# Three edits around the second attention branch: a Sigmoid table load, the order of values and scores, and one branch product

## The chip, the cores and the metric

The kernel runs on one core of a Trainium2 chip. The metric is device time in microseconds (us) of one execution. Times of the kernel before come from three executions; the profile is of one further execution.

## The reference

One decoder layer on 1024 tokens of width 1024. For this change only the first half matters:

```python
h = rms_norm(x, g_pre_mix) * (1 + scale_m) + shift_m
qa, ka, va, qb, kb, vb, f_logit, gate_logit = split(h @ w_in)
o_a = sliding_window_gqa_sinks(rope(qa), rope(ka), va, sinks)      # branch A, 8 heads
o_b = forgetting_attention(qb, kb, vb, log_sigmoid(f_logit + b_f)) # branch B, 8 heads, causal
gates = sigmoid(gate_logit)
merged = gates[0] * (o_a @ w_branch_a) + gates[1] * (o_b @ w_branch_b)
y = merged @ w_out
```

Branch B computes, for each head, scores of every query against all earlier keys plus a bias, a softmax over them, and the product of the probabilities with the values. A dense SwiGLU feed-forward layer follows, which the change does not touch.

## The kernel before

Every engine runs a program written out by hand, and semaphores order them. float32 products are made of three matmuls of split operands (high and low parts), so a tile that a matmul reads is first copied (`_hi`, on ScalarE) and then subtracted (`_lo`, on VectorE).

Attention is one software pipeline over steps `gp`, from `FIRST` to `NG - 1` = 127, walked by each engine in its own loop. Steps 0 to 31 are branch A. Then come four pairs of heads of branch B with 24 steps each; pair `pb` starts at step `step0(pb)` = 32 + 24 `pb`. A step is one group of transposed probabilities. For a step, TensorE

- computes `scores(r)` of those score rows (128 queries against their keys) whose `issue_step` is `gp`; row `i` of a pair has (i + 1) * 128 keys, and the widest row has i = 7. Rows 4, 5, 6 and 7 of a pair are issued at its steps 0, 1, 2 and 4;
- runs pieces of the projections of later chunks (`project`, L2143) as filling work, at a pair's first step 7 matmuls;
- transposes the probabilities of step `gp + 1` (`transpose_p`, L2224) into PSUM bank 4 or 5;
- multiplies the transposed probabilities of step `gp` with the values (`times_v`, L2251 and L2252) into PSUM bank 6.

At a pair's steps 0 and 5 (`between`), transposes come first, then scores and filling work, then `times_v`. Bank 6 is the only bank for the outputs: the first `times_v` of an output unit waits on `o_taken` until the unit before has been read out. That read-out takes a copy on ScalarE (`out_half`, L1081 to L1086), which waits for the last `times_v` of the old unit, and an addition on VectorE (`out_add`, L1555 to L1559). At a pair's first step the old unit is the last one of the pair before (or of branch A), and its last `times_v` is one step earlier. Scores of a row are taken by VectorE (`score_stat`, L1525) and exponentiated by ScalarE (L1061). `scores` of row 5 waits on `s_taken` until VectorE has taken row 4.

The probabilities of a pair's widest row are normalised by ScalarE (L1127, a Copy with a scale) and VectorE (L1543), each one head; the transposes of a pair's step 8 wait for both through `norm_wide`. The very last widest row (r = 47) is normalised at step 110. At steps 111, 113, 119 and 127 ScalarE computes the first four Sigmoid gates (`sg`, L1132), after all Exp of the kernel.

After the pipeline come eight quarters `q` of gates and branch products. `branch(0)` has four products of 12 matmuls each (L1993), into banks 4, 5, 6 and 3. The first reads branch A's output only; bank 4 last held step 126's transposes, bank 6 the outputs. The last outputs of branch B go to memory and come back as `ob_raw` (SyncE), are split by GpSimd, and are read from `branch(4)` on.

Of the kernel before, what the change touches and what calls it, by code (L numbers as in the profile page):

```python
# [23 lines left out]
ACT = mybir.ActivationFunctionType  # L24

P = 128
# [13 lines left out]
def hybrid_layer(nc, x, c, positions, w_ada, b_ada, g_pre_mix, g_post_mix, w_in, b_f, sinks,  # L40
# [3 lines left out]
    NTOK = S // P  # L44
# [38 lines left out]
    def small(name, shape, dt=F32):  # L83
        size = 2 if dt == BF16 else 4
        for n in shape[1:]:
            size *= n
        o = cursor[0]
        cursor[0] += (size + 31) // 32 * 32
        return at(name, o, shape, dt)
# [3 lines left out]
    ones = small("ones", [P, P])  # L93
# [20 lines left out]
    z = small("z", [P, NTOK, B_H])  # L114
    credit = small("credit", [P, 8])
    scratch = small("scratch", [P, 1])
    ssq_b = small("ssq_b", [P, NTOK])
    ssq_z = small("ssq_z", [P, 2 * NTOK])
    var = small("var", [P, 32])
# [113 lines left out]
    A_T, B_P = 2 * NTOK, 4  # L233
    NG = 2 * A_T + B_P * 3 * NTOK
    N_S = A_T + B_P * NTOK
# [14 lines left out]
    def den_step(r):  # L250
        if r < 2:
            return 2 * r - 5
        return s_step[r] + (3 if r < A_T else 1 if r == A_T + 3 else 2)
# [14 lines left out]
    def widest(r):  # L268
        return r >= A_T and score_parts(r)[2] == NTOK - 1
# [150 lines left out]
    for m in range(DN):  # L420
        name, j = dn_step_of(m)
# [55 lines left out]
    with ExitStack() as ctx:  # L477
# [469 lines left out]
        def _(act):  # L947
# [167 lines left out]
            for gp in range(FIRST, NG + 2):  # L1115
                if 0 <= gp < NG:
                    group_hi(gp)
                for u, at_step in enumerate(o_step):
                    if at_step + 1 == gp:
                        out_half(u)  # L1120
                if gp == LAST_COPY:
                    copy_last()
                for r in range(N_S):
                    if widest(r) and den_step(r) == gp:
                        act.wait_ge(rden_ok, r + 1)
                        row = s_row[NTOK - 1][:, 1]
                        nc.scalar.activation(row, row, ACT.Copy, scale=rden[:, r % 4, 1:2]).then_inc(norm_wide, 1)  # L1127
                for j in evac_at[gp]:
                    if j >= N_PROJ:
                        act.wait_ge(proj_ready, j + 1)  # L1130
                        act.wait_ge(s_taken, rows_taken(N_S))
                        nc.scalar.activation(sg[:, j - N_PROJ], PS[:, chunk_bank(j)], ACT.Sigmoid).then_inc(g_done, 1)  # L1132
                    elif j >= N_ROPE + 4:
                        chunk_hi(j)
                for r in range(N_S):
                    if r < A_T and gp - s_step[r] in (1, 2):
                        exps_a(r, gp - s_step[r] - 1)
                    elif r >= A_T and s_step[r] + 1 == gp:
                        exps_b(r)
                for j in evac_at[gp]:  # L1140
                    if N_ROPE <= j < N_ROPE + 4:
                        chunk_hi(j)
                for u, at_step in enumerate(o_step):
                    if at_step + 2 == gp:
                        out_send(u)
# [843 lines left out]
        def _(pe):  # L1989
# [214 lines left out]
            def transpose_p(gp):  # L2204
                is_a, pb, g, h, kb = group_parts(gp)
                if gp < 2:
                    pe.wait_ge(proj_taken, 5 + gp)
                else:
                    pe.wait_ge(grp_lo, gp - 1)
                if is_a:  # L2210
                    t = gp // 2
                    pe.wait_ge(norm_ok, t + 1)
                    for b in range(1 if g == 0 else 2):
                        for pl in range(2):
                            c = (2 * b + pl) * P
                            ins = nc.tensor.transpose(PS[:, 4 + gp % 2, c:c + P], p_a[t % 3][:, 2 * h + pl, b * P:(b + 1) * P],  # L2216
                                                      ident[:, :])
                else:
                    pe.wait_ge(norm_ok, rows_normed(A_T + NTOK * pb + 4 * g + 4))
                    if g == 1:  # L2220
                        pe.wait_ge(norm_wide, 2 * pb + 2)
                    i0 = max(4 * g, kb)
                    for i in range(i0, 4 * g + 4):
                        ins = nc.tensor.transpose(PS[:, 4 + gp % 2, (i - i0) * P:(i - i0 + 1) * P],  # L2224
                                                  s_row[i][:, h, kb * P:(kb + 1) * P], ident[:, :])
                ins.then_inc(grp_ready, 1)

            def times_v(gp):
                is_a, pb, g, h, kb = group_parts(gp)
                n = group_cols(gp)  # L2230
                u = gp // 2 if is_a else A_T + 4 * pb + 2 * g + h
                if (h if is_a else kb) == 0:
                    if u == 0:
                        pe.wait_ge(proj_taken, 9)
                    else:
                        pe.wait_ge(o_taken, u)
                pe.wait_ge(grp_lo, gp + 1)
                p_hi, p_lo = pt_hl[gp % 3]
                if is_a:
                    v = [va_hl[:, max(g - 1, 0) + b, h] for b in range(1 if g == 0 else 2)]  # L2240
                    c0, m = 2 * P * h, 2 * P
                    first, last = True, True
                else:
                    v = [vb_hl[:, kb, 2 * pb + h]]
                    c0, m = NT - n, n
                    first, last = kb == 0, kb == 4 * g + 3
                for b, vv in enumerate(v):
                    both = vv.rearrange("p a d -> p (a d)")
                    cols = slice(b * m, (b + 1) * m)
                    whole = PS[:, 6, c0:c0 + m]  # L2250
                    nc.tensor.matmul(whole, both, p_hi[:, cols], start=first and b == 0, stop=False)  # L2251
                    ins = nc.tensor.matmul(whole, both, p_lo[:, cols], start=False, stop=last and b == len(v) - 1)  # L2252
                ins.then_inc(pv_done, 1)
# [11 lines left out]
            for gp in range(FIRST, NG):  # L2265
                between = 0 <= gp < 2 * A_T and gp % 2 == 0 or gp >= 2 * A_T and (gp - 2 * A_T) % (3 * NTOK) in (0, 5)
                for r in range(N_S):
                    if issue_step[r] == gp and not between:
                        scores(r)
                if not between:  # L2270
                    for j, first, end in mm_at[gp]:
                        project(j, first, end)
                if 0 <= gp + 1 < NG:
                    transpose_p(gp + 1)
                if between:
                    for r in range(N_S):
                        if issue_step[r] == gp:
                            scores(r)
                    for j, first, end in mm_at[gp]:
                        project(j, first, end)  # L2280
                if gp >= 0:
                    times_v(gp)


# [7 lines left out]
                                      [a[:, k, ch * NT:(ch + 1) * NT] for a in act_hl], k == 0, k == KD - 1)  # L2292
                    ins.then_inc(g_ready, 1)

            def branch(q):
                n = N_ATT + 3 * q + 2
                pe.wait_ge(w_split, n + 1)
                pe.wait_ge(oa_split if q < 4 else ob_split, 4)
                if q == 0:
                    pe.wait_ge(proj_taken, N_PROJ)  # L2300
                    pe.wait_ge(s_taken, rows_taken(N_S))
                for j in range(4):
                    if q == 0 and j < 2:
                        pe.wait_ge(grp_lo, NG - 1 + j)
                    elif q == 0 and j == 2:
                        pe.wait_ge(o_taken, len(o_step))
                    if j == 3:
                        pe.wait_ge(g_done, 4 * q + 4)
                    elif q > 0:
                        pe.wait_ge(br_taken, 4 * (q - 1) + j + 1)  # L2310
                    for kk in range(4):
                        ins = product(PS[:, BR_BANK[j]], [w[:, n % 2, 2 * kk + j // 2] for w in w_hl],
                                      [o[:, kk, (j % 2) * NT:(j % 2 + 1) * NT] for o in (oa_hl if q < 4 else ob_hl)],
                                      kk == 0, kk == 3)
                    ins.then_inc(br_ready, 1)
# [6 lines left out]
            for q in range(8):  # L2322
                if q > 0:
                    gates(q)
                branch(q)
                if q > 0:
                    for a in (*(ada_blocks(0) if q == 1 else ()), *ada_blocks(q)):
                        ada_sum(a)
# [166 lines left out]
```

## Time and profile before

| what | value |
| --- | --- |
| median of 3 executions | 1424.96 us (1424.74 to 1425.32) |
| the profiled execution, its own time | 1424.89 us |
| its span, first to last instruction | 1423.1 us |
| TensorE (PE) busy | 1396.0 us, 98% |
| VectorE (DVE) busy | 984.1 us, 69% |
| ScalarE (ACT) busy | 559.8 us, 39% |
| GpSimd (POOL) busy | 579.9 us, 41% |
| mean granted TensorE clock | 1.000 |

The span is what the profile shows of the execution; some 1.8 us of its time lie around it. PE is TensorE's matmuls, PEld its weight loads, which run ahead under the matmuls. Matmuls are pipelined: a 512-column matmul is shown as 0.39 us, but one starts every 0.23 us. In a timeline a row is: start in us, length in us, engine, line of the kernel, operation, written tile <- read tiles, shapes, count; brackets give the idle time of that engine just before and what ended it.

### The profile page before, as it was taken

The numbers are of one execution on the slowest core, as the hardware profiler recorded it, in microseconds if no ns is written. First come the engines' busy times: TensorE is split into PE (matmuls) and PEld (weight loads), VectorE is DVE, ScalarE is ACT, GpSimd is POOL, SyncE is SP. The second block draws the span as 40 slices with busy tenths as digits, with TensorE's granted clock in tenths as the row PEclk, the third lists the DMA queues.
The fourth block names the chain that finished last, engine by engine and source line by source line (L and its number), as shares of the span: only waits on it lengthen the run. The fifth ranks groups of instructions, "written<-read, shape, count | busy, mean of one in ns | idle before, by whom it ended". The sixth has DMA issues, their size and how long they took to land.

```text
span 1423.1 us, 19825 instructions
## 1 busy us (share of the span) xinstructions
PE 1396.0 (98%) x6926; PEld 1143.6 (80%) x6926; DVE 984.1 (69%) x1402; ACT 559.8 (39%) x1133; POOL 579.9 (41%) x467
## 2 busy tenths in 40 slices
PE   5999999999999999999999999999999999999998
PEld 2898787777778888888888888888888888888886
DVE  5776797665554666766744896667667766697767
ACT  4721487555551000100433543333333333464443
POOL 1315755234264444333302247767677774100000
PEclk9999999999999999999999999999999999999999
DMA  9501021111322645343342254444434446976773
GB/s 343 162 16 28 12 89 54 53 60 38 111 75 92 168 118 160 111 116 101 107 146 74 75 148 134 132 147 147 130 125 120 131 128 222 317 230 198 247 236 118
DMA packets 174811, 185.69 MB, mean 130 GB/s; under 512 B 15904, under 2 KB 128648, under 8 KB 174096
## 3 DMA queue, kind: packets, MB, share of 16 engines
q1 hardware_dynamic: 168480, 179.40, 40.2%
q10 hardware_dynamic: 6256, 5.31, 1.2%
q8 instruction: 45, 0.74, 0.2%
q14 instruction: 30, 0.25, 0.1%
HBM read 148.98 MB, written 35.69 MB: 130 GB/s over the span
## 4 chain that ended last, share of the span: by engine, by line
PE 92%; DVE 4%; ACT 3%; issue 1%; DMA 0%; SPq 0%; DVEq 0%; ACTq 0%
PE PS L1993 70%; PE PS L2143 10%; PE PS L2197 2%; PE PS L2224 2%; PE PS L2251 2%; PE PS L2252 2%; PE PS L2008 1%; PE PS L2180 1%; PE PS L2216 1%; DVE rope_b L1460 1%; DMA xin<-in_x_dram 0%; DVE xin L1436 0%; PE PS L2319 0%; PE PS L2201 0%; ACT s_row L1061 0%
## 5 line engine op out<-in xcount | busy, mean ns | idle before, releaser
L919 POOL TENSOR_TENSOR ws_lo<-s_tmp,ws_hi 128x512 fp32r<-128x512 f32 x76 | 117.6, 1548 | 84.0 <-ACT ws_hi L1236 84.0
L1548 DVE TENSOR_TENSOR pt_lo<-PS,pt_hi 128x512 fp32r<-128x512 f32 (+3 forms) x128 | 74.2, 579 | 73.9 <-ACT pt_hi L1072 73.7
L1993 PE MATMUL PS<-T_hi,ws_hi 128*128 128x512 f32 x320 | 124.5, 389 | 0.0
L1993 PE MATMUL PS<-T_lo,ws_hi 128*128 128x512 f32 x320 | 124.5, 389 | 0.0
L1993 PE MATMUL PS<-T_hi,ws_lo 128*128 128x512 f32 x320 | 124.5, 389 | 0.0
L1993 PE MATMUL PS<-db_hi,da_hi 128*128 128x512 f32 x308 | 119.8, 389 | 0.0
L1993 PE MATMUL PS<-db_lo,da_hi 128*128 128x512 f32 x308 | 119.8, 389 | 0.0
L1993 PE MATMUL PS<-db_hi,da_lo 128*128 128x512 f32 x308 | 119.8, 389 | 0.0
L828 POOL CAST w_hi<-wraw 128x1024 fp32r<-128x1024 f32 x39 | 45.0, 1153 | 180.7 <-PE PS L1993 112.8
L1993 PE MATMUL PS<-act_hi,w_hi 128*128 128x512 f32 x288 | 113.3, 393 | 0.0
L1993 PE MATMUL PS<-act_hi,w_lo 128*128 128x512 f32 x288 | 112.1, 389 | 0.0
L1993 PE MATMUL PS<-act_lo,w_hi 128*128 128x512 f32 x288 | 112.1, 389 | 0.0
L830 POOL TENSOR_TENSOR w_lo<-wraw,w_hi 128x1024 fp32r<-128x1024 f32 x39 | 99.6, 2553 | 3.2
L1072 ACT ACTIVATE pt_hi<-PS 128x512 fp32r<-128x512 f32 (+3 forms) x128 | 65.2, 510 | 87.5 <-PE PS L2224 78.9
L1152 ACT ACTIVATE sg<-PS 128x512 f32<-128x512 f32 x28 | 16.8, 600 | 207.6 <-PE PS L1993 207.6
L2143 PE MATMUL PS<-act_hi,w_hi 128*128 128x512 f32 x240 | 97.2, 405 | 0.1
L2143 PE MATMUL PS<-act_lo,w_hi 128*128 128x512 f32 x240 | 95.5, 398 | 0.0
L2143 PE MATMUL PS<-act_hi,w_lo 128*128 128x512 f32 x240 | 94.8, 395 | 0.0
L1993 PE MATMUL PS<-act_hi,ws_hi 128*128 128x512 f32 x240 | 93.4, 389 | 0.0
L1993 PE MATMUL PS<-act_lo,ws_hi 128*128 128x512 f32 x240 | 93.4, 389 | 0.0
L1993 PE MATMUL PS<-act_hi,ws_lo 128*128 128x512 f32 x240 | 93.4, 389 | 0.0
L1236 ACT ACTIVATE ws_hi<-s_tmp 128x512 fp32r<-128x512 f32 x80 | 50.1, 628 | 87.9 <-PE PS L1993 75.4
(336 smaller groups left out, 3698.4 us busy)
## 6 DMA issues: line engine op xcount, KB each, us to landing
dn_raw<-ff_dram SPq DMA_DIRECT2D x66, 256.0 KB, 4.2
adaraw<-in_w_ada_dram SPq DMA_DIRECT2D x32, 512.0 KB, 4.0
wraw<-in_w_in_dram SPq DMA_DIRECT2D x25, 512.0 KB
wraw<-in_w_ffn_in_dram SPq DMA_DIRECT2D x24, 512.0 KB, 5.0
ff_dram<-sl SPq DMA_DIRECT2D x22, 512.0 KB, 6.1
w2t<-in_w_ffn_out_dram SPq DMA_DIRECT2D x22, 512.0 KB, 6.8
w2sum_dram<-w2s SPq DMA_DIRECT2D x11, 1024.0 KB, 5.8
dn_raw<-w2sum_dram SPq DMA_DIRECT2D x44, 256.0 KB, 4.6
```

Source lines behind the costliest of these rows:

```text
L828: pool.tensor_copy(w_hl[0][:, slot], wraw[:, slot]).then_inc(w_hi_ok, 1)
L830: pool.tensor_tensor(w_hl[1][:, slot], wraw[:, slot], w_hl[0][:, slot].bitcast(F32), ALU.subtract)\
L919: pool.tensor_tensor(ws_hl[i][1][:, :, :], left(par, i), ws_hl[i][0][:, :, :].bitcast(F32), ALU.subtract)\
L1072: nc.scalar.activation(pt_hl[gp % 3][0][:, 0:n], PS[:, 4 + gp % 2, 0:n], ACT.Copy).then_inc(grp_hi, 1)
L1236: nc.scalar.activation(ws_hl[i][0][:, :, :], left(par, i), ACT.Copy).then_inc(fs_hi, 1)
L1548: nc.vector.tensor_tensor(pt_hl[gp % 3][1][:, 0:n], PS[:, 4 + gp % 2, 0:n], pt_hl[gp % 3][0][:, 0:n].bitcast(F32), ALU.subtract).then_inc( ...
L1993: ins = nc.tensor.matmul(out_ap, lhs[a], rhs[b], start=first and i == 0, stop=last and i == 2)
L2143: ins = nc.tensor.matmul(PS[:, bank], w_hl[a][:, n % 2, k], act_hl[b][:, k, ch * NT:(ch + 1) * NT], start=(m == 0), stop=(m == 3 * KD - 1))
L2197: nc.tensor.matmul(dst[h][:, c0:c0 + n], qb_hl[pb % 2][x][rows, i * P:(i + 1) * P], kb_hl[pb % 2][y][rows, c0:c0 + n], start=(e == 0), sto ...
L2224: ins = nc.tensor.transpose(PS[:, 4 + gp % 2, (i - i0) * P:(i - i0 + 1) * P], s_row[i][:, h, kb * P:(kb + 1) * P], ident[:, :])
L2251: nc.tensor.matmul(whole, both, p_hi[:, cols], start=first and b == 0, stop=False)
L2252: ins = nc.tensor.matmul(whole, both, p_lo[:, cols], start=False, stop=last and b == len(v) - 1)
```

## The change

Three edits:

1. ScalarE runs a Sigmoid of one column into a new tile `sig_first` at step 110, ahead of its wait for the last widest row's denominator.
2. At the first step of each of the four pairs (steps 32, 56, 80, 104), TensorE runs `times_v(gp)` after the transposes of step `gp + 1` and ahead of the scores and the filling work, no longer behind them.
3. The last `times_v` (step 127) moves out of the loop, behind the first of the four products of `branch(0)`.

```diff
+    sig_first = small("sig_first", [P, 1])
...
                     if widest(r) and den_step(r) == gp:
+                        if r == N_S - 1:
+                            nc.scalar.activation(sig_first[:, :], ones[:, 0:1], ACT.Sigmoid)
                         act.wait_ge(rden_ok, r + 1)
...
                 if 0 <= gp + 1 < NG:
                     transpose_p(gp + 1)
+                pair_start = gp >= 2 * A_T and (gp - 2 * A_T) % (3 * NTOK) == 0
+                if pair_start:
+                    times_v(gp)
                 if between:
                     for r in range(N_S):
                         if issue_step[r] == gp:
                             scores(r)
                     for j, first, end in mm_at[gp]:
                         project(j, first, end)
-                if gp >= 0:
+                if 0 <= gp < NG - 1 and not pair_start:
                     times_v(gp)
...
-            def branch(q):
+            def branch(q, parts=range(4)):
                 n = N_ATT + 3 * q + 2
-                pe.wait_ge(w_split, n + 1)
-                pe.wait_ge(oa_split if q < 4 else ob_split, 4)
-                if q == 0:
+                if 0 in parts:
+                    pe.wait_ge(w_split, n + 1)
+                    pe.wait_ge(oa_split if q < 4 else ob_split, 4)
+                if q == 0 and 0 in parts:
                     pe.wait_ge(proj_taken, N_PROJ)
                     pe.wait_ge(s_taken, rows_taken(N_S))
-                for j in range(4):
+                for j in parts:
...
-                branch(q)
+                    branch(q)
+                else:
+                    branch(0, (0,))
+                    times_v(NG - 1)
+                    branch(0, (1, 2, 3))
```

## Rows read from the trace of the kernel before

**Rows 1.** The page's chain that ended last: shares of the span by engine.
```profile
PE 92%; DVE 4%; ACT 3%; issue 1%; DMA 0%; SPq 0%; DVEq 0%; ACTq 0%
```

**Rows 2.** Windows: stretch, length, busy of PE, PEld, DVE, ACT, POOL, granted clock, DMA.
```profile
291.80:342.50 50.70, 50.53 (x304) 39.13 (x304) 30.77 (x74) 29.06 (x66) 16.32 (x19) 1.00 0.17 53
...
1406.00:1423.00 17.00, 11.11 (x49) 8.85 (x48) 11.57 (x20) 4.07 (x12) 0.00 (x0) 0.97 0.37 136
```

**Rows 3.** Timeline of PE at the start of pair 1 (steps 56 and 57).
```profile
291.83 0.50 PE L2197 MATMUL PS<-kb_hi,qb_hi 64*128 64x512 f32 x2
...
293.02 0.28 PE L2201 MATMUL PS<-maskb,identb 128*128 128x128 bf16 x2
...
294.59 0.39 PE L2143 MATMUL PS<-act_hi,w_hi 128*128 128x512 f32 x1
...
295.05 0.40 PE L2252 MATMUL PS<-pt_lo,vb_hl 128*128 128x512 f32 x1
295.38 0.50 PE L2197 MATMUL PS<-kb_hi,qb_hi 64*128 64x512 f32 x2
```

**Rows 4.** Timeline of DVE in the same stretch.
```profile
292.41 0.69 DVE L1559 TENSOR_TENSOR ostage<-PS,ostage 64x512 f32<-64x512 f32 x1
293.34 0.82 DVE L1525 CUSTOM_DVE_ANT_0 s_row<-PS,cs 128x640 f32<-128x640 f32 x1 [0.24 <-PE PS L2201]
...
294.84 0.08 DVE L1525 DVE_READ_ACCUMULATOR2_ANT nm<- 128x1 f32 x1
```

**Rows 5.** Timeline at the start of pair 0 (steps 32 and 33), PE and DVE.
```profile
241.10 0.50 PE L2197 MATMUL PS<-kb_hi,qb_hi 64*128 64x512 f32 x2
...
242.25 0.43 DVE L1556 TENSOR_TENSOR ostage<-PS,ostage 64x256 f32<-64x256 f32 x1
...
243.85 0.39 PE L2143 MATMUL PS<-act_hi,w_hi 128*128 128x512 f32 x1
...
244.62 0.50 PE L2197 MATMUL PS<-kb_hi,qb_hi 64*128 64x512 f32 x2
```

**Rows 6.** Timeline around the last widest row and the first Sigmoid (steps 110 to 112).
```profile
411.79 1.15 ACT L1127 ACTIVATE s_row<-s_row,rden 128x1024 f32<-128x1024 f32 x1 [0.56 <-DVE rden L1539]
411.79 1.71 DVE L1543 TENSOR_SCALAR s_row<-s_row,rden 128x1024 f32<-128x1024 f32 x1
...
413.12 1.28 ACT L1132 ACT_TABLE_LOAD   x1
...
413.65 0.63 PE L2224 MATMUL PS<-ident,s_row 128*128 128x128 f32 x4 [0.17 <-DVE s_row L1543]
...
414.41 0.60 ACT L1132 ACTIVATE sg<-PS 128x512 f32<-128x512 f32 x1
...
415.52 0.59 ACT L1086 ACTIVATE ostage<-PS 64x512 f32<-64x512 f32 x1
...
416.26 0.69 DVE L1559 TENSOR_TENSOR ostage<-PS,ostage 64x512 f32<-64x512 f32 x1
...
417.00 0.50 PE L2251 MATMUL PS<-pt_hi,vb_hl 128*128 128x512 f32 x1 [0.46 <-DVE ostage L1559]
...
417.34 0.39 PE L2252 MATMUL PS<-pt_lo,vb_hl 128*128 128x512 f32 x1
```

**Rows 7.** Timeline of PE at the end of the pipeline (steps 126 and 127, `branch(0)`).
```profile
440.15 0.28 PE L2252 MATMUL PS<-pt_lo,vb_hl 128*128 128x256 f32 x1
...
440.89 0.33 PE L2251 MATMUL PS<-pt_hi,vb_hl 128*128 128x128 f32 x1 [0.46 <-DVE pt_lo L1548]
...
441.17 0.44 PE L1993 MATMUL PS<-oa_hi,w_hi 128*128 128x512 f32 x1
```

**Rows 8.** Timeline: loads of `ob_raw` issued by SyncE, their first reader on POOL.
```profile
444.85 2.07 SPq L648 DMA_DIRECT2D ob_raw<-oT_dram  x4
...
456.69 2.04 POOL L845 CAST ob_hi<-ob_raw 128x1024 fp32r<-128x1024 f32 x1
```

**Rows 9.** Instructions by tile, for `ob_raw`: its loads from issue to landing.
```profile
DMA to landing us min/median/max: 3.4/5.4/6.7
```

## The prediction

> **What bounds the kernel now.** I read the chain of waits first. It gives TensorE 92% of the span [rows 1], so any microsecond in which TensorE (PE) stands still is lost, and work taken off ScalarE or VectorE gains nothing unless PE waited for it. Next the table of windows: from pair 1's first scores to pair 2's PE is busy 50.53 of 50.70 us [rows 2]. The pipeline of branch B is full, with nearly no idle time to win and none to absorb a new wait. Then the timelines of the places that the change touches: a pair's first step [rows 3 to 5], the last widest row [rows 6] and the end of the pipeline [rows 7]. The reader is to look there for one thing: at what time does the semaphore fire that the moved work waits on, and what did PE do until then.
>
> **Edit 2, values ahead of scores (four places, and the largest term).** No instruction is added. `times_v` of a pair's first step opens a new output unit in bank 6, so it waits on `o_taken`, the end of VectorE's addition for the unit before. That unit's last `times_v` ran one step earlier, so its read-out has just begun. In pair 1 the addition ends at 292.41 + 0.69 = 293.10 [rows 4]. Before, that was hidden: PE began the scores at 291.83, did its 7 filling matmuls and came to the values at 294.81 (295.05 less one slot of 0.24) [rows 3], 1.7 us after the semaphore. In the new order the values stand first, the wait ends at 293.10, and everything behind it in PE's queue waits too: the scores of row 4, the 7 filling matmuls, then the scores of row 5. The addition cannot come earlier, since what feeds it (the last values, ScalarE's copy, VectorE's queue) is the same as before.
>
> Worked out for pair 1. PE resumes 0.05 us after the addition, as at step 112, where it ended at 416.95 and PE began at 417.00 [rows 6]: so at 293.15. The first value matmul after a wait takes 0.34 us to the next (417.00 to 417.34 [rows 6]) and from the second to the scores it is 0.33 (295.05 to 295.38 [rows 3]). The scores start at 293.82 where they started at 291.83: 1.99 later. The last filling matmul moves from 294.59 to 296.58 [rows 3], and as no values follow it any more, the scores of row 5 come 0.33 later, at 296.91. They also wait for VectorE to take row 4. It starts 0.04 us after the scores' last matmul (293.02 + 0.28 = 293.30, then 293.34) and is done at 294.92 [rows 3, 4]; 1.99 later is 296.91, and PE goes on 0.05 after that: 296.96 against 295.38 before [rows 3], **1.58 us lost**. Pairs 2 and 3 repeat pair 1 row by row, so three times 1.58 is 4.74.
>
> Pair 0 starts behind branch A, whose read-out has two additions; the later ends at 242.68 [rows 5]. Values at 242.73, scores at 242.73 + 0.34 + 0.33 = 243.40 against 241.10, so 2.30 later; the last filling matmul at 243.85 + 2.30 = 246.15, row 5's scores 0.33 behind it at 246.48 against 244.62 [rows 5], plus 0.04 for VectorE as above: **1.90 us lost**. Edit 2 together: +6.6 us.
>
> Its bounds. Below: only the time that the semaphore fires after the scores' old start counts, 1.27 us in three pairs (293.10 - 291.83 [rows 3, 4]) and 1.58 in pair 0 (242.68 - 241.10 [rows 5]), 5.4 in all. Above: the slot that the values leave behind the filling work is not won back, because row 4 is taken too late; then the whole delay of the scores stays, 3 x 1.99 + 2.30 = 8.3. I take 6.6, for each step of it has a row. What is late next: row 4's exponentials, by some 2 us, but rows 5 to 7, PE and all that follows move together by 1.58, so later waits of a pair neither grow nor shrink.
>
> **Edit 1, the table load moved one step ahead.** Times here are those of the trace before; edit 2 moves them all alike. Before, the load of 1.28 us stood behind step 111's copy; it delayed the Sigmoid, step 112's copies and the addition, and PE waited 0.46 us for it, until 417.00 [rows 6]. Now it starts when ScalarE has finished step 110's copy, at 411.23 (411.79 less the idle 0.56). With the Sigmoid of one column (an estimate of 0.2; the trace has none) ScalarE reaches the normalising Copy at 412.71, not at 411.79. The Copy of 1.15 then ends at 413.86, behind VectorE's half of the row (411.79 + 1.71 = 413.50), so it, not VectorE, releases step 112's transposes: with the same 0.15 from release to start, 414.01 against 413.65, a new wait of 0.36. Against that, ScalarE's path to the addition loses the 1.28 and gains 0.92, so `o_taken` comes 0.36 earlier, at 416.59. PE, which was ready at 417.00 - 0.46 = 416.54, is now ready at 416.90 and finds it there. Net: 416.90 for 417.00, **-0.1 us**. Bounds: -0.46, if the Copy's delay costs nothing, and +0.36, if the old wait stays whole. Most of the load goes from one wait into another.
>
> A rule weighed here: the Trainium skill, "ScalarE: Activation LUTs", section "What ACT_TABLE_LOAD costs", counts a switch of sets as 1283 ns of load plus some 1380 ns of drain. By it the Copy would end 1.38 us later still, and this edit would cost about 1.2 us, not gain 0.1. The trace disagrees: the load started at 413.12 and the Sigmoid at 414.41, 1.29 later [rows 6], with no drain to be seen. The rule also says that a load stands right before the activation that needs it, which is how the trace has it.
>
> **Edit 3, one branch product moved up.** Before, PE had started step 126's last matmul at 440.15 and waited 0.46 us for VectorE's low part of step 127; the first branch matmul came at 441.17 [rows 7]. Now 12 branch matmuls, which need none of it, run first. They start one 256-column slot behind 440.15, at about 440.28, and in the 12 x 0.23 = 2.7 us that they take the low part is long there. The two value matmuls follow at their own pace, 0.28 together (440.89 to 441.17 [rows 7]). So the branch's work is ahead by 441.17 - 440.28 - 0.28 = 0.61: **-0.6 us**, between -0.46 (the idle time alone) and -0.66.
>
> What becomes late: the last read-out of bank 6, the store and the reload of `ob_raw`, by 2.1 us (2.7 less 0.6). The loads were issued from 444.85 to 446.92 [rows 8] and landed 5.4 us after issue in the median, 6.7 at most [rows 9]; so at the latest they are there at 446.92 + 2.1 + 6.7 = 455.7. GpSimd first reads them at 456.69, or 0.6 earlier now, 456.1 [rows 8]. Hidden, with under half a microsecond to spare in that worst case; PE needs the split parts four quarters later. The product into bank 6 comes two products behind the values, 5 us, while its read-out took 2.
>
> **The sum.** +6.6 - 0.1 - 0.6 = +5.9 us on the profiled execution's 1424.89, so 1430.8. That execution lies 0.07 below the median of the runs, which changes nothing in the last digit that matters. With the bounds: 5.4 - 0.46 - 0.66 = +4.3 to 8.3 + 0.36 - 0.46 = +8.2, so 1429.2 to 1433.1.
>
> **Rivals.**
> - *The delay is given back (not slower).* If the rest of a pair ran with slack, PE would make up the 1.58 us by shortening later waits, and only edits 1 and 3 would remain: 1424.9 - 0.7 = 1424.2, the same within measurement. For it: VectorE and ScalarE are busy only 30.77 and 29.06 of a pair's 50.70 us [rows 2], so they could catch up. Against it: PE's idle time is 50.70 - 50.53 = 0.17 us in a whole pair [rows 2]; it decides only if a pair had over 1.3 us of idle PE. Chance 0.05.
> - *Waits bring the clock down (much slower).* PE would stand still for some 1.5 us four times. Had the granted clock fallen from 2.4 to 1.2 GHz after each, the 7 filling matmuls and scores behind it (3.5 us from 291.83 to 295.38 [rows 3]) would take twice as long: 4 x 3.5 = 14 us more, 1445. Against it: at the span's end PE is busy only 11.11 of 17.00 us and the clock shown is still 0.97 [rows 2]. Chance 0.03.
> - *The scores do not wait (faster, a little).* If PE took the scores ahead of the waiting values, edit 2 would cost nothing and leave 1424.2 again. Against it: PE stood idle for 0.46 us until 417.00 with filling matmuls queued behind the waiting values [rows 6]. Chance 0.02.
>
> **How the numbers follow.** The forecast of 1430.8 has 0.90, the given-back delay 0.05, the clock 0.03, the overtaking scores 0.02. The range is that of the bounds, a little wider on the low side for a price that I have missed: 1428.8 to 1433.2. No more than 2 in 10 lies outside. About 0.2%, 2.85 us, is what a measurement of this kernel tells from no change: slower by more than that 0.93, same 0.06, faster 0.01.
>
> **What would show it.** In the changed kernel's timeline PE stands idle before L2251 at the four pair starts, some 1.1 to 1.7 us each, released by VectorE's `ostage`; a pair lasts 1.6 us longer from one start of scores to the next. Around step 112 the table load stands before the normalising Copy, step 112's transposes wait for ScalarE's half, and the wait at the values is nearly gone. At the end branch matmuls start right behind step 126's values. Wrong would be: no idle time at the pair starts, or pairs of 50.7 us as before.

## The result, and the profile after

The changed kernel takes 1430.92 us (median of 6 runs, 1429.51 to 1433.46), the kernel before beside it 1424.88 (6 runs, 1424.45 to 1425.43). The ratio is 1.0043, with a 95% interval of 1.003 to 1.0056: slower by 0.43%, or 6.0 us, against a forecast of 1430.8.

The profiled execution of the changed kernel took 1430.46 us, with a span of 1428.7 us against 1423.1 before. Lines of the code around the change are 3 higher than before (L2254 and L2255 are the values, L2200 the scores, L2146 the filling work, L2227 the transposes).

The chain of waits of the changed kernel, by engine, beside [rows 1]:

```profile
PE 92%; DVE 4%; ACT 2%; DMA 1%; issue 1%; SPq 0%; DVEq 0%; ACTq 0%
```

TensorE (PE) still sets the time, so most of the 5.6 us should show as its own idle time. Its waits from 230 to 460 us, which hold all of branch B (line of the waiting instruction, what ended the wait, us in all, times, longest):

```profile
PE PS L2254 <- DVE ostage L1562: 4.3, 3, 1.4
PE PS L2254 <- DVE ostage L1559: 1.8, 2, 1.6
...
PE PS L2227 <- ACT s_row L1130: 0.4, 1, 0.4
```

The first row is the values at the start of pairs 1, 2 and 3 (1.42 each), the second is mostly pair 0 (1.56; the other 0.28 stands in branch A, where the kernel before has one of 0.30). Both wait for VectorE's read-out of bank 6. The last row is the new wait of edit 1. Next the timeline of the changed kernel at the start of pair 1, beside [rows 3, 4]:

```profile
292.70 0.52 PE L2227 MATMUL PS<-ident,s_row 128*128 128x128 f32 x3
293.88 0.70 DVE L1562 TENSOR_TENSOR ostage<-PS,ostage 64x512 f32<-64x512 f32 x1
294.63 0.50 PE L2254 MATMUL PS<-pt_hi,vb_hl 128*128 128x512 f32 x1 [1.42 <-DVE ostage L1562]
294.97 0.39 PE L2255 MATMUL PS<-pt_lo,vb_hl 128*128 128x512 f32 x1
295.30 0.50 PE L2200 MATMUL PS<-kb_hi,qb_hi 64*128 64x512 f32 x2
...
298.03 0.39 PE L2146 MATMUL PS<-act_hi,w_hi 128*128 128x512 f32 x1
298.29 0.08 DVE L1528 DVE_READ_ACCUMULATOR2_ANT nm<- 128x1 f32 x1
298.52 0.50 PE L2200 MATMUL PS<-kb_hi,qb_hi 64*128 64x512 f32 x2
```

PE ends the transposes, stands idle until the addition ends at 294.58, and starts 0.05 us later. Row 5's scores wait for VectorE to have taken row 4 (298.37) and start 0.15 us after it. What this does to a whole pair is seen in the windows from row 5's scores of one pair to those of the next (stretch, length, busy of PE, PEld, DVE, ACT, POOL, granted clock, DMA):

```profile
246.08:298.52 52.44, 50.82 (x304) 39.16 (x305) 30.78 (x74) 29.12 (x67) 16.32 (x18) 1.00 0.15 48
298.52:351.00 52.48, 50.87 (x304) 39.22 (x305) 30.79 (x74) 29.07 (x67) 16.34 (x18) 1.00 0.16 51
351.00:403.45 52.45, 50.84 (x305) 39.16 (x306) 30.80 (x74) 29.06 (x67) 16.34 (x18) 1.00 0.22 81
```

The same stretches in the kernel before:

```profile
244.62:295.38 50.76, 50.58 (x307) 39.15 (x306) 30.91 (x74) 29.29 (x66) 16.34 (x18) 1.00 0.16 51
295.38:346.07 50.69, 50.51 (x305) 39.15 (x304) 30.77 (x74) 29.06 (x66) 16.32 (x18) 1.00 0.17 53
346.07:396.81 50.74, 50.56 (x306) 39.14 (x305) 30.80 (x74) 29.08 (x66) 16.34 (x18) 1.00 0.27 93
```

With the same work of every engine, each pair has become 1.68 to 1.79 us longer, at full clock. Some 1.43 us of it is idle PE (1.61 to 1.62 us a pair, 0.18 before). The other 0.24 to 0.36 us is shown as busy time of about the same number of matmuls; a matmul behind a wait is shown longer (the first values of pair 1 0.50 us, 0.40 before).

The timeline of the changed kernel around the moved table load (steps 111 and 112), beside [rows 6]:

```profile
417.88 1.28 ACT L1127 ACT_TABLE_LOAD   x1
418.43 1.72 DVE L1546 TENSOR_SCALAR s_row<-s_row,rden 128x1024 f32<-128x1024 f32 x1
418.71 0.36 PE L2254 MATMUL PS<-pt_hi,vb_hl 128*128 128x256 f32 x1
419.17 0.20 ACT L1127 ACTIVATE sig_first<-ones 128x1 f32<-128x1 f32 x1
419.28 1.14 ACT L1130 ACTIVATE s_row<-s_row,rden 128x1024 f32<-128x1024 f32 x1
420.56 0.63 PE L2227 MATMUL PS<-ident,s_row 128*128 128x128 f32 x4 [0.43 <-ACT s_row L1130]
...
422.58 0.69 DVE L1562 TENSOR_TENSOR ostage<-PS,ostage 64x512 f32<-64x512 f32 x1
423.33 0.50 PE L2254 MATMUL PS<-pt_hi,vb_hl 128*128 128x512 f32 x1
```

The wait of 0.46 at the values [rows 6] is gone and one of 0.43 at the transposes has come. The end of the pipeline in the changed kernel, beside [rows 7, 8]:

```profile
446.49 0.28 PE L2255 MATMUL PS<-pt_lo,vb_hl 128*128 128x256 f32 x1
446.61 0.40 PE L1996 MATMUL PS<-oa_hi,w_hi 128*128 128x512 f32 x1
...
449.35 0.22 PE L2254 MATMUL PS<-pt_hi,vb_hl 128*128 128x128 f32 x1
449.41 0.28 PE L2255 MATMUL PS<-pt_lo,vb_hl 128*128 128x128 f32 x1
449.52 0.45 PE L1996 MATMUL PS<-oa_hi,w_hi 128*128 128x512 f32 x1
...
453.19 2.07 SPq L649 DMA_DIRECT2D ob_raw<-oT_dram  x4
```

Branch products start 0.12 us behind step 126's last matmul, and the values of step 127 find their operands ready.

Two more rows of the kernel before, step 110's values and the 13th branch matmul:

```profile
412.07 0.36 PE L2251 MATMUL PS<-pt_hi,vb_hl 128*128 128x256 f32 x1
...
443.97 0.39 PE L1993 MATMUL PS<-oa_hi,w_hi 128*128 128x512 f32 x1
```

Matching one instruction of both traces gives the running balance of the change. At the last transposes ahead of pair 0's moved values, so ahead of what the three edits move, PE is 0.55 us *earlier* than before (240.68 before, 240.13 after); at step 110's values (412.07 before, 418.71 after) 6.64 later; at step 112's values (417.00 [rows 6] and 423.33) 6.33; at step 126's last (440.15 [rows 7] and 446.49) 6.34; at the 13th branch matmul (443.97 and 449.52) 5.55, and at the end 5.6. So edit 2 costs 6.64 + 0.55 = 7.2 us, edit 1 gains 0.3, edit 3 gains 0.8, and 0.5 is gained where nothing seemed to change.

### The profile page after: what moved, and what is told of

Its sections match the earlier page's. It is cut to its first block, busy times and chain, and to the rows that moved or that the text cites. A ratio compares the mean times of both kernels' runs of the same rounds, so it can differ in the third digit from the quotient of the medians.

```text
span 1428.7 us, 19817 instructions
## 1 busy us (share of the span) xinstructions
PE 1397.0 (98%) x6917; PEld 1143.9 (80%) x6926; DVE 980.4 (69%) x1402; ACT 559.4 (39%) x1134; POOL 580.3 (41%) x467
## 4 chain that ended last, share of the span: by engine, by line
PE 92%; DVE 4%; ACT 2%; DMA 1%; issue 1%; SPq 0%; DVEq 0%; ACTq 0%
PE PS L1996 69%; PE PS L2146 10%; PE PS L2200 2%; PE PS L2227 2%; PE PS L2254 2%; PE PS L2255 2%; PE PS L2011 1%; DMA wada<-in_w_ada_dram 1%; PE PS L2183 1%; PE PS L2219 1%; DVE rope_b L1463 1%; PE PS L2021 1%; PE PS L2326 0%; PE PS L2204 0%; ACT p_a L1051 0%
## 5 line engine op out<-in xcount | busy, mean ns | idle before, releaser
L2146 PE MATMUL PS<-act_hi,w_hi 128*128 128x512 f32 x240 | 97.2, 405 | 0.2
L2146 PE MATMUL PS<-act_lo,w_hi 128*128 128x512 f32 x240 | 95.5, 398 | 0.0
L2146 PE MATMUL PS<-act_hi,w_lo 128*128 128x512 f32 x240 | 94.8, 395 | 0.0
L874 POOL TENSOR_SCALAR s_row<-s_row,rden 128x128 f32<-128x128 f32 (+6 forms) x56 | 38.3, 697 | 120.2 <-DVE rden L1542 120.2
```

The lines of the kernel that those rows point to most:

```text
L874: ins = pool.tensor_scalar(pr, pr, rden[:, r % 4, hd:hd + 1], 1.0, ALU.mult, ALU.mult)
L2146: ins = nc.tensor.matmul(PS[:, bank], w_hl[a][:, n % 2, k], act_hl[b][:, k, ch * NT:(ch + 1) * NT], start=(m == 0), stop=(m == 3 * KD - 1))
```

## The experiments

All times beside each are of the kernel before on the same chip.

### Edits 1 and 3 without edit 2

```diff
-                pair_start = gp >= 2 * A_T and (gp - 2 * A_T) % (3 * NTOK) == 0
-                if pair_start:
-                    times_v(gp)
...
-                if 0 <= gp < NG - 1 and not pair_start:
+                if 0 <= gp < NG - 1:
```

> Edits 1 and 3 kept, edit 2 undone. My theory: edit 2 is the whole loss (about +7 us in the changed kernel's trace), edit 3 gains about 0.6 and edit 1 about 0.3, so 1424.9 - 0.9 = 1424.0 us. Rival A, the table load or the moved branch product is part of the loss: 1426 us or more.

Measured: 1423.57 us (11 runs, 1422.64 to 1424.70), before 1425.29; ratio 0.9988, interval 0.9979 to 0.9997. All of the loss is edit 2's. This version is faster than both kernels, and 1.7 us below the one before; how much of that the edits themselves give is taken up under "The new tile alone, unused".

### Edit 2 alone, on the kernel before

```diff
                     transpose_p(gp + 1)
+                pair_start = gp >= 2 * A_T and (gp - 2 * A_T) % (3 * NTOK) == 0
+                if pair_start:
+                    times_v(gp)
...
-                if gp >= 0:
+                if gp >= 0 and not pair_start:
                     times_v(gp)
```

> Edit 2 alone, edits 1 and 3 undone. My theory: about 1424.9 + 7 = 1431.9 us, one wait of some 1.4 us on VectorE's read-out at each pair start. Rival A: 1429 us or less. Rival C, the waits also bring the granted clock down in some executions: executions spread over 2 us or more and the mean granted clock stays below 1.000 in the slower ones.

Measured: 1433.42 us (5 runs, 1432.54 to 1434.90); ratio 1.0057, interval 1.0044 to 1.0071. That is 8.1 us more than before, 0.9 over the 7.2 read above, with runs 2.4 us apart at mean clocks of 0.996 to 0.999, as rival C had it. The timeline of the profiled execution at pair 1 shows what adds to the wait (lines as in the kernel before; the values are L2251):

```profile
295.19 0.50 PE L2251 MATMUL PS<-pt_hi,vb_hl 128*128 128x512 f32 x1 [1.42 <-DVE ostage L1559]
...
296.28 0.64 PE L2197 MATMUL PS<-kb_lo,qb_hi 64*128 64x512 f32 x2
...
298.54 0.63 PE L2143 MATMUL PS<-act_lo,w_hi 128*128 128x512 f32 x1
298.96 0.62 PE L2143 MATMUL PS<-act_hi,w_lo 128*128 128x512 f32 x1
299.39 0.43 PE L2143 MATMUL PS<-act_hi,w_hi 128*128 128x512 f32 x1
299.66 0.40 PE L2143 MATMUL PS<-act_lo,w_hi 128*128 128x512 f32 x1
```

and its windows, that short stretch and the pair behind it:

```profile
295.84:300.44 4.60, 4.60 (x23) 3.48 (x22) 2.05 (x5) 1.27 (x3) 0.00 (x0) 0.63 0.40 114
300.44:352.87 52.43, 50.82 (x305) 39.16 (x305) 30.47 (x73) 28.59 (x65) 16.34 (x18) 1.00 0.16 51
```

After the idle 1.42 us, matmuls of 512 columns follow each other every 0.43 us, not every 0.23, until 299.39; the granted clock is 0.63 over the stretch. From row 4's scores to row 5's it took 4.60 us, where the undisturbed pair above took 298.52 - 295.30 = 3.22: a fall of the clock costs 1.4 us here. It came at one of the four pair starts of this execution; from row 4's scores to row 5's the other three took 3.22 to 3.24 us at 1.00.

### Edits 1 and 3, values between scores and filling work

```diff
-                if pair_start:
-                    times_v(gp)
                 if between:
                     for r in range(N_S):
                         if issue_step[r] == gp:
                             scores(r)
+                    if pair_start:
+                        times_v(gp)
                     for j, first, end in mm_at[gp]:
                         project(j, first, end)
```

> Edits 1 and 3, and at a pair's first step the values stand between the scores and the filling matmuls: the same move by half the way. My theory: the scores end at the moment when the old unit's read-out does (293.11 against 293.10 in pair 1), so PE waits some 0.05 us in three pairs and 0.4 in pair 0, and the next row's scores start as before: 1424.0 + 0.5 = 1424.5 us at most. Rival B, values ahead of the filling matmuls cost by their place and not by the wait: 1426 us or more.

Measured: 1423.87 us (11 runs, 1423.63 to 1424.25); ratio 0.999, interval 0.9981 to 0.9999. That is not told apart from the kernel without edit 2. The scores alone cover the read-out nearly whole, as the timeline of this kernel at pair 1 shows; at the four pair starts the values wait once, 0.16 us in pair 0.

```profile
292.48 0.28 PE L2204 MATMUL PS<-maskb,identb 128*128 128x128 bf16 x2
292.62 0.50 PE L2254 MATMUL PS<-pt_hi,vb_hl 128*128 128x512 f32 x1
...
293.19 0.40 PE L2146 MATMUL PS<-act_hi,w_hi 128*128 128x512 f32 x1
```

So what costs is not that the values run earlier, but that they run ahead of the *scores*, while bank 6 is still being read.

### Edits 1 and 3, filling work, then values, then scores

```diff
                 if pair_start:
+                    for j, first, end in mm_at[gp]:
+                        project(j, first, end)
                     times_v(gp)
                 if between:
                     for r in range(N_S):
                         if issue_step[r] == gp:
                             scores(r)
+                if between and not pair_start:
                     for j, first, end in mm_at[gp]:
```

> Edits 1 and 3, and a pair's first step in the order transposes, 7 filling matmuls, values, scores. The read-out's 1.5 us are now covered by filling, so if the wait on bank 6 is all that edit 2 costs (rival D), the time is that of edits 1 and 3 alone, 1424.0 us. My theory has a second wait: row 4's scores start 1.96 us later and nothing stands between them and row 5's, which wait until VectorE has taken row 4; PE then stands there for some 1.6 us at each pair start: 1424.0 + 7 = 1431 us.

Measured: 1437.04 us (5 runs, 1435.46 to 1438.67), before 1425.29; ratio 1.0084, interval 1.007 to 1.0098. Six microseconds more than expected. At the pair starts PE no longer waits for the read-out, but for VectorE's `nm`, with which row 4 is taken (waits from 230 to 460 us):

```profile
PE PS L2200 <- DVE nm L1528: 7.0, 4, 1.8
```

and its windows of a pair show where the rest is:

```profile
245.69:298.49 52.80, 50.76 (x305) 39.30 (x306) 30.80 (x74) 29.13 (x67) 16.30 (x18) 1.00 0.14 48
298.49:352.72 54.23, 52.19 (x304) 40.37 (x305) 30.78 (x74) 29.04 (x67) 16.30 (x18) 0.97 0.15 50
```

With nothing left between the scores of rows 4 and 5, PE waits 1.76 us for `s_taken`, and a pair is 2.0 us longer than before (52.80 and 50.76) where the clock holds. In the next stretch PE's *busy* time grows from 50.76 to 52.19 for the same work, with the clock at 0.97: another 1.4 us. The second wait that stands behind the first is shown; the clock needed a test of its own.

### The same, with PE kept busy through the wait

Seven matmuls are added behind row 4's scores; their results are thrown away, in a bank that the next group overwrites.

```diff
                             scores(r)
+                    if pair_start:
+                        for _ in range(7):
+                            nc.tensor.matmul(PS[:, 4 + gp % 2], identb[:, :], maskb[:, :, :].rearrange("p a n -> p (a n)"), start=True, stop=True)
```

> The kernel of the run with filling first, with 7 extra matmuls of 512 columns (bf16 constants, result not used, into the transposes' bank that has just been read) where PE waited 1.76 us for VectorE behind row 4's scores. They take 7 x 0.23 = 1.6 us and fit into the wait, so the order and every semaphore stay as they were. My theory: three of four pair starts there ran their next matmuls at half the granted clock, some 1.5 us each, because PE had stood still; with PE kept busy the dips go and only the waits remain: 1425.3 - 0.9 + 4 x 2.04 = 1432.5 us against 1437.0. Rival: the dips have nothing to do with the idle time, or the extra matmuls only add to it: 1437 us or more, again with a spread of 3 us.

Measured: 1431.56 us (5 runs, 1430.87 to 1431.71), before 1425.14; ratio 1.0043, interval 1.0029 to 1.0056. Useless work made the kernel 5.5 us faster (5.3 when each is set against the kernel before on its own chip). At this place PE waits at most 0.3 us now, and the pair is back at full clock:

```profile
299.08:351.87 52.79, 52.24 (x311) 39.90 (x312) 30.78 (x74) 29.05 (x67) 16.30 (x18) 1.00 0.16 51
```

So in the kernel without them 2.0 us a pair were the wait, and the rest was the clock. The result lies 0.9 below the 1432.5 expected: that sum took 0.9 for the gain of edits 1 and 3, whose own run gained 1.7.

### Edit 3 alone

The diff is the last part of the change: `branch(0, (0,))`, `times_v(NG - 1)`, `branch(0, (1, 2, 3))`.

> Edit 3 alone. My theory: the branch product covers the wait for step 127's low part, 0.62 us: 0.6 below the kernel before; the difference to edits 1 and 3 together, 0.3 us, is edit 1's. Rival: edit 3 is worth nothing (the reload of the last outputs comes late instead).

Measured: 1424.58 us (11 runs, 1424.10 to 1425.49), before 1425.14; ratio 0.9997, interval 0.9988 to 1.0006. The 0.6 has the expected size, but the interval doesn't tell it from nothing.

### Edit 3, and the Sigmoid one step later

```diff
-    PAIR_EVAC = ((5, 9, 15, 23), (7, 9, 15, 23))
+    PAIR_EVAC = ((5, 9, 15, 23), (8, 9, 15, 23))
```

> Edit 3, no early Sigmoid, and the first Sigmoid gate of the last pair taken at step 112 in place of 111, so that its table load stands behind step 112's copies and read-out. My theory: the load then delays neither the last widest row nor the read-out before step 112's values, so PE's 0.46 us there go, and step 112's transposes wait as before: 1.1 below the kernel before, the best of these kernels by 0.1 to 0.2. Rival: the load now delays step 113's copies and PE waits there: no better than edit 3 alone.

Measured: 1424.70 us (11 runs, 1424.43 to 1425.82), before 1425.14; ratio 0.9996, interval 0.9987 to 1.0005. Nothing over edit 3 alone: the theory missed, and the rival, that PE waits later, was nearer. The wait at step 112's values is gone; the timeline shows a new one a step later:

```profile
417.03 1.28 ACT L1132 ACT_TABLE_LOAD   x1
...
418.32 0.60 ACT L1132 ACTIVATE sg<-PS 128x512 f32<-128x512 f32 x1
419.07 0.47 PE L2143 MATMUL PS<-act_hi,w_hi 128*128 128x512 f32 x1 [0.43 <-ACT sg L1132]
```

The filling work needs the bank that the late Sigmoid frees. In three places, then, the load of 1.28 us stands behind a wait of PE: 0.46 before, 0.43 with edit 1 (0.17 was there already [rows 6]) and 0.43 here.

### Edit 1 alone

```diff
+    sig_first = small("sig_first", [P, 1])
...
+                        if r == N_S - 1:
+                            nc.scalar.activation(sig_first[:, :], ones[:, 0:1], ACT.Sigmoid)
```

> Edit 1 alone. My theory: in the trace step 112's transposes wait 0.3 us longer for ScalarE's half of the row and the values of step 112 no longer wait 0.46 us: net 0.3 below the kernel before, which these rounds can hardly tell from nothing. Rival: with a drain behind the load, as the Trainium skill's page on the tables counts it, the edit costs 1 us or more.

Measured: 1424.14 us (11 runs, 1423.07 to 1425.31), before 1425.14; ratio 0.9993, interval 0.9984 to 1.0002. 1.0 us less, where the trace gives the edit 0.3 around step 112. The drain of the rival did not show. In the profiled execution, the fastest of the eleven (1423.07), PE was 1.6 us ahead by step 31 already (239.12 against 240.68). The suspect is the first line.

### The new tile alone, unused

```diff
+    sig_first = small("sig_first", [P, 1])
```

> The kernel before with nothing but the tile of edit 1 allocated, no Sigmoid: all later tiles move a little in memory. Edit 1 alone measured 1.0 us below the kernel before, its trace shows 0.3 us at step 112 and the other 0.6 us in the stage before the pairs. My theory: that stage differs from execution to execution by its first loads and has nothing to do with the tile, so this kernel is the same as before within 0.4 us. Rival: the shifted addresses make the first stage faster, some 0.6 us below before.

Measured: 1424.28 us (11 runs, 1423.51 to 1425.79), before 1425.16; ratio 0.9992, interval 0.9983 to 1.0001. My theory missed by the medians: a tile that no instruction touches gives 0.9 of edit 1's 1.0 us, though the interval just reaches 1. Its windows in the first stage, where SyncE's loads run without a pause (last two columns: share of the DMA engines, GB/s), of this kernel:

```profile
13.00:38.00 25.00, 21.62 (x90) 10.36 (x92) 19.50 (x30) 11.18 (x18) 2.83 (x4) 0.96 1.06 401
```

and of the kernel before:

```profile
13.00:38.00 25.00, 21.56 (x102) 10.63 (x102) 19.36 (x31) 13.81 (x20) 2.40 (x4) 1.00 1.06 385
```

At the same share of the engines 401 GB/s are moved, not 385. It is so in the other traces: 385 in all four kernels without the tile (before, edit 2 alone, and both with edit 3 but not edit 1), 400 or 401 in all nine with it, the changed kernel among them. Over 25 us that is 25 x (1 - 385/401) = 1.0 us, an estimate. The profiled execution of this kernel was its slowest, 1425.79 us: the clock was 0.96 here and up to 100 us, as in the profiled execution of edit 3 with the later Sigmoid (1425.82), which has no tile. Where the clock stayed at 1.00 up to there, the traces agree with the rate: step 30's first values start at 237.36 to 238.68 us in the eight kernels with the tile and at 238.80 to 239.33 in the four without it (the next run among them), 0.8 us later in the mean. What the tile does is move others: it takes 32 bytes of each partition, and the rounding behind the small tiles makes that 64 for all the large ones.

### The large tiles 128 bytes further on

```diff
-    P_END = (cursor[0] + 63) // 64 * 64
+    P_END = (cursor[0] + 63) // 64 * 64 + 128
```

> The kernel before, with nothing changed but the place of its large tiles: they all begin 128 bytes further on in each partition (the small tiles stay). The new tile of edit 1 takes 32 bytes, and the rounding behind the small tiles makes that 64 bytes for the large ones. From 13 to 38 us of the span, where loads run without a pause, the four kernels without the new tile that I have profiles of moved 385 GB/s, and the nine with it 400 to 401. Theory: what counts is where the tiles begin, in steps of 128 bytes, so that 128 bytes more is as good as none: 385 GB/s again and 1425.2 us, within 0.4 of before. Rival: any other place than that of before, or more distance to the small tiles, is better: 400 GB/s and some 1424.2 us. A third reading, that the small tiles behind the new one matter and not the large ones, also gives 385 here, so a slow result is less telling than a fast one.

Measured: 1425.09 us (11 runs, 1424.73 to 1425.49), before 1425.27; ratio 0.9999, interval 0.999 to 1.0008. Its first stage:

```profile
13.00:38.00 25.00, 21.71 (x100) 10.68 (x102) 19.36 (x31) 13.39 (x20) 2.41 (x4) 1.00 1.05 385
```

A move by 128 bytes is as good as none, one by 64 is worth 4% of the rate (401/385). As the programs are built, the large tiles begin at byte 7104 of each partition before, at 7168 with the tile and at 7232 here; only 7168 is a multiple of 128, and of 256. The third reading is still open: no run moved the large tiles by 64 bytes and left the small ones, though SyncE's loads in that stage go to large tiles only.

### The change, with PE kept busy ahead of the values

```diff
                 if pair_start:
+                    pe.wait_ge(proj_taken, N_ROPE + 4 * group_parts(gp)[1] + 4)
+                    for _ in range(5):
+                        nc.tensor.matmul(PS[:, 7], identb[:, :], maskb[:, :, :].rearrange("p a n -> p (a n)"), start=True, stop=True)
                     times_v(gp)
```

> The changed kernel with 5 extra matmuls of 512 columns (bf16 constants, result overwritten) into the projections' bank ahead of the values at each pair start, 5 x 0.23 = 1.15 us inside the wait of 1.42 us. Every semaphore and the order stay. My theory: the half-clock stretches that follow the wait in some executions go, the wait itself stays: about 1430.0 us, executions within 1 us of each other, the same as the fastest executions of the changed kernel. Rival: idle time and clock are not connected: the same median and spread as the changed kernel beside it.

Measured: 1430.29 us (5 runs, 1429.75 to 1430.55), before 1425.16; ratio 1.0034, interval 1.0021 to 1.0048. The runs of this kernel lie within 0.8 us, those of the change below within 3.0, and a pair lasts 52.4 to 52.5 us, as in the changed kernel: the wait stays, filled. The extra matmuls have a wait of their own, on VectorE's `qb_lo` (the low part of the queries), some 0.3 us in three pairs; it delays nothing behind the values.

### The changed kernel again, beside it

Nothing was edited.

> The changed kernel again, beside the one that is kept busy. My theory: executions from 1429.5 to 1433.5 us, those above 1431 with a mean granted clock below 0.999 and one or more pair starts followed by matmuls 0.43 us apart in place of 0.23. Rival: the spread comes from the first loads: the clock is the same in slow and fast executions.

Measured: 1431.41 us (5 runs, 1430.01 to 1433.03), before 1425.16; ratio 1.0042, interval 1.0028 to 1.0056. By each run's mean clock: 1430.01 at 0.999 and 1430.30 at 1.000, 1431.41 at 0.998, 1432.74 and 1433.03 at 0.997. The profile is of the 1432.74, and has falls of the clock at pairs 0 and 1, none behind (windows from row 4's scores to row 5's, pairs 0 to 3):

```profile
242.72:247.00 4.28, 4.26 (x24) 3.23 (x23) 1.73 (x5) 0.80 (x2) 0.00 (x0) 0.70 0.45 123
296.24:300.84 4.60, 4.60 (x22) 3.47 (x21) 2.05 (x5) 1.27 (x3) 0.00 (x0) 0.63 0.43 114
350.08:353.30 3.22, 3.13 (x22) 2.31 (x22) 1.73 (x5) 0.80 (x2) 0.00 (x0) 1.00 0.61 163
402.53:405.75 3.22, 3.13 (x22) 2.31 (x22) 1.72 (x5) 0.79 (x2) 0.00 (x0) 1.00 0.02 5
```

The two falls cost 1.1 and 1.4 us against the 3.22 at full clock, 2.4 together; 1432.74 less the 1430.0 to 1430.3 of the runs at full clock is 2.4 to 2.7. So what makes this execution slow is the pair starts at which the clock falls. That the other slow runs of the change have the same cause is supported by the kernel kept busy, whose runs don't spread; their own traces were not taken, and a low mean clock alone does not say where it fell, as the profiled execution of the tile alone shows (0.997, with the fall ahead of the pairs).

## Why the prediction was right, step by step

**Edit 2.** Right in place, cause and nearly in size: forecast +6.6, measured +7.2. PE waits for `o_taken`, 1.42 us in three pairs and 1.56 in pair 0, and row 4's scores start 2.00 us later in pair 1 (1.99 forecast). A pair is 1.68 to 1.79 longer, not 1.58, and pair 0 is 2.0 longer (240.68 to 244.62 before, 240.13 to 246.08 now), not 1.90. The step that was mis-sized is the start of row 5's scores: they were to begin 0.05 us after VectorE has taken row 4 and began 0.15 after (298.37 to 298.52 in pair 1, and 0.15 to 0.16 in the other three). So of the slot of 0.46 that the values leave behind the filling work, 0.33 was won back, not 0.41; four times 0.10 is 0.4 of the 0.6 us that were missing. The 0.05 taken from step 112 [rows 6] held for the values (294.58 to 294.63), not for these scores; the sum had a 0.15 too, at step 112's transposes. Why the one is longer stays open. It isn't scores as such: in the kernel before, row 4's began 0.05 us after VectorE's `qb_lo` (291.78 to 291.83). That VectorE's taking of row 4 is a second wait behind the first was in the sum, and the filling-first run shows it by itself, at 1.76 us.

**Edit 1.** Forecast -0.1, measured -0.3 in the trace. As forecast, the normalising Copy is late and the transposes wait, and the wait at the values goes. The Copy began 0.85 us behind the start of VectorE's half (418.43 to 419.28), where the sum had 0.92, and the transposes lost 0.27, not 0.36 (412.07 to 413.65 before, 418.71 to 420.56 now). The rest is the old wait, which was worth more than its 0.46: the values came 1.05 us after the start of step 113's transposes (415.95 to 417.00) and come 0.43 after it now (422.90 to 423.33), since the end of a pipelined matmul, from which the idle time is counted, is modelled. The rule of the drain was weighed at about 1.2 us; by the prediction's own figures it is -0.1 + 1.38 = 1.3. The drain of some 1380 ns that the Trainium skill counts ("ScalarE: Activation LUTs", section "What ACT_TABLE_LOAD costs") is not in this trace either: the load of 1.28 us ends at 419.16 and the next activation begins at 419.17.

**Edit 3.** Forecast -0.6, between -0.46 and -0.66; the trace gives 0.8 (443.97 - 440.15 = 3.82 from step 126's last matmul to the 13th branch matmul before, 449.52 - 446.49 = 3.03 now). The values of step 127 take 0.17 us behind other matmuls, not the 0.28 that they took behind a wait, and the 12 branch matmuls 2.74, not 2.80. `ob_raw` is read without a wait that shows on PE, as worked out. One reading was wrong and did no harm: the product into bank 6 stands one product behind the values, not two, so some 2.7 us and not 5; the read-out of bank 6 ended at 451.04, ahead of that product at 452.31.

**Two terms were not in the sum, and nearly cancelled.** The first is the place of the large tiles: I costed the allocation of `sig_first` at nothing and did not name it. It is the 0.5 us by which PE is ahead before the pairs in this trace, 0.8 in the mean of the traces and 0.9 by the runs of the tile alone, whose interval just reaches no change. The second is the clock, which I made a rival at 0.03 with a fall at all four pair starts, 14 us. It was neither that nor nothing: it falls at some pair starts of some executions, and a fall costs up to 1.4 us, not 3.5, for full speed is back before row 5's scores. The profiled execution of the change has no fall at a pair start, those of edit 2 alone and of the repeat have. That 1430.8 came within 0.1 us of the median is in part luck: the trace has +7.2 - 0.3 - 0.8 - 0.5 = +5.6 where the sum had +6.6 - 0.1 - 0.6 = +5.9, and the median is another 0.4 higher, which fits executions whose clock fell.

**The other rivals.** The delay is not given back: every pair is longer by the whole delay, and no shorter wait later in it makes up for it. The scores don't pass the waiting values: at pair 1 they start at 295.30, behind both values.

## What to carry to other kernels

When work is moved ahead in an in-order queue, ask when the semaphore that it waits on fires, and leave in front of it just enough work that needs nothing to cover that: here the scores alone did (1423.87 us with the values behind them), and the change without edit 2 is the version to keep (1423.57), though 0.9 of its 1.7 us comes with the place of the tiles, by the runs of the tile alone. A wait of 1.4 us on TensorE is priced with a possible half-clock stretch behind it, and a spread of the runs that a profile of one execution doesn't show is the sign to look for one. A change that allocates even a tiny tile moves the tiles behind it: compare the rate of the DMAs before a gain is put down to the instructions.

## What the runs showed of the hardware that was not expected

- *A short wait can halve the clock, but need not.* Behind idle times of 1.4 to 1.8 us matmuls of 512 columns went at one per 0.43 us for some 3.5 us (edit 2 alone, granted clock 0.63 over 4.60 us; 512 columns in 0.43 us are the pace of the lower level, 1.2 GHz), while the same wait in the profiled execution of the change left it at 1.00. Seven matmuls whose results nobody reads took 5.5 us off the filling-first kernel (1437.04 to 1431.56). What decides whether the clock falls at one pair and not at the next was not settled.
- *Where the tiles begin bears on the rate of the loads.* With the large tiles 64 bytes further on (and the small ones behind the new tile 32) 385 GB/s became 401; with the large ones alone 128 bytes further on it stayed at 385. The Trainium skill, "DMA: Bandwidth & Descriptors", section "How a descriptor splits into AXI transactions", says that where a descriptor doesn't start at a multiple of 256 bytes, its first transaction starts below it and the bytes fetched ahead of its start cost beats for nothing. The traces agree in direction: 7168 is such a multiple, 7104 and 7232 aren't. But what moved here is the side that is written, and the page speaks of bytes fetched. The runs don't tell 256 from 128 either, as none had the tiles at an odd multiple of 128, and that the loss lies in the descriptors was argued, not shown.
